# High rows of the split activations at a distance of 448 words, on lines of 256 bytes

### Which function is being tuned?

```python
def _layer(x, cond, lp, ctx, rope):
    sh1, sc1, g1, sh2, sc2, g2 = _modulation(cond, lp['w_ada'], lp['b_ada'])
    h = _rmsnorm(x, lp['norm1_w']) * (1 + sc1) + sh1
    u = h @ lp['w_in']
    ...
    mix = jnp.concatenate([y_ssd, y_ret, y_mla], axis=-1)
    x = x + g1 * (mix @ lp['w_out'])
    h2 = _rmsnorm(x, lp['norm2_w']) * (1 + sc2) + sh2
    a, gt = jnp.split(h2 @ lp['ffn_w1'], 2, axis=-1)
    x = x + g2 * ((jax.nn.silu(a) * gt) @ lp['ffn_w2'])
```

### What was edited?

The high rows get a distance of 448 words (1792 bytes, seven lines of 256 bytes) instead of 388 words (1552 bytes). 32 unused words (128 bytes) are put ahead of them, so that the first begins on such a line. The placeholder of the tensor that shares the memory of the low rows grows with them. No instruction and no transfer is added or left out, and the widths that the instructions read and write stay as they are.

```diff
+ROW = 448
...
         x = sb("x", [P, KD, T])
+        sb("row_line", [P, 32])
 
         with ExitStack() as place:
-            sb("below_squares", [P, KD * TW + KW2 * T], F32, place)
+            sb("below_squares", [P, KD * ROW + KW2 * T], F32, place)
             sq_c = sb("sq_c", [P, KW2, T], F32, place)[:]
-        h_hi, h_lo = sb("h_hi", [P, KD, TW], F32R), sb("h_lo", [P, KD, T], F32R)
+        h_hi, h_lo = sb("h_hi", [P, KD, ROW], F32R), sb("h_lo", [P, KD, T], F32R)
```

### Where does the old version spend its time?

One profiled execution on the slowest core, in us unless ns is written; L12 is line 12 of the kernel. 1 busy time (PEld: TensorE's weight loads), 2 busy tenths in 40 slices (PEclk: granted clock), 3 DMA queues, 4 the chain that ended last, 5 costly groups with the idle time before them and its releaser, 6 DMA issues.

```text
span 1020.8 us, 15786 instructions
## 1 busy us (share of the span) xinstructions
PE 989.5 (97%) x6264; PEld 910.2 (89%) x6264; DVE 729.1 (71%) x1243; ACT 449.4 (44%) x730; POOL 102.8 (10%) x99
## 2 busy tenths in 40 slices
PE   8999999999999999999999999999999999999995
PEld 4798894789999999999999889567999999999995
DVE  5697878878888879657678887896889555553333
ACT  3466556455333333333335665544643333333321
POOL 0003333003000000000001332300200000000000
PEclk9999999999999999999999999999999999999998
DMA  9842246225454554354442234541544333323331
GB/s 384 354 181 98 90 160 235 105 86 225 188 209 163 196 204 192 109 187 156 172 155 84 73 125 165 179 161 42 206 165 164 124 124 123 123 85 121 134 113 62
DMA packets 30681, 158.79 MB, mean 156 GB/s; under 512 B 3424, under 2 KB 4384, under 8 KB 20128
## 3 DMA queue, kind: packets, MB, share of 16 engines
q1 hardware_dynamic: 28896, 145.96, 39.3%
q10 hardware_dynamic: 1728, 12.06, 2.8%
HBM read 155.48 MB, written 2.52 MB: 155 GB/s over the span
## 4 chain that ended last, share of the span: by engine, by line
PE 84%; DVE 8%; ACT 3%; DMA 3%; issue 1%; ACTq 1%; POOL 0%; SPq 0%; DVEq 0%; POOLq 0%
PE ps L527 17%; PE ps L529 17%; PE ps L528 17%; PE ps L520 8%; PE ps L521 8%; PE ps L522 8%; DMA adas<-wada_dram 3%; DVE wlo L1421 2%; DVE v L1605 1%; PE ps L556 1%; ACT whi L1097 1%; PE ps L990 1%; ACTq L1147 1%; PE ps L969 1%; PE ps L788 1%
## 5 line engine op out<-in xcount | busy, mean ns | idle before, releaser
L527 PE MATMUL ps<-h_hi,whi 128*128 128x388 f32 x1040 | 355.7, 342 | 2.7 <-DVE wlo L1421 2.2
L529 PE MATMUL ps<-h_hi,wlo 128*128 128x386 f32 x1040 | 351.6, 338 | 0.0
L528 PE MATMUL ps<-h_lo,whi 128*128 128x384 f32 x1040 | 350.8, 337 | 0.0
L1421 DVE TENSOR_TENSOR wlo<-stage,whi 128x2048 fp32r<-128x2048 f32 (+2 forms) x106 | 219.5, 2071 | 104.0 <-ACT whi L1097 103.0
L1097 ACT ACTIVATE whi<-stage 128x2048 fp32r<-128x2048 f32 (+2 forms) x106 | 184.3, 1739 | 208.3 <-PE ps L529 129.3
L527 PEld LDWEIGHTS ps<-h_hi,whi 128*128 128x128 f32 x1040 | 195.3, 188 | 8.0 <-issue 6.8
L528 PEld LDWEIGHTS ps<-h_lo,whi 128*128 128x128 f32 x1040 | 196.3, 189 | 0.3
L529 PEld LDWEIGHTS ps<-h_hi,wlo 128*128 128x128 f32 x1040 | 195.3, 188 | 0.0
L520 PE MATMUL ps<-hid_hi,whi 128*128 128x384 f32 x352 | 118.4, 336 | 0.0
L522 PE MATMUL ps<-hid_hi,wlo 128*128 128x384 f32 x352 | 118.3, 336 | 0.0
L521 PE MATMUL ps<-hid_lo,whi 128*128 128x384 f32 x352 | 118.3, 336 | 0.0
(11 more groups left out here) (310 smaller groups left out, 1259.4 us busy)
## 6 DMA issues: line engine op xcount, KB each, us to landing
stage<-wf_dram SPq DMA_DIRECT2D x44, 1024.0 KB, 4.8
adas<-wada_dram SPq DMA_DIRECT2D x80, 512.0 KB, 5.8
stage<-wf_dram SPq DMA_DIRECT2D x32, 704.0 KB, 4.0
stage<-win_dram SPq DMA_DIRECT2D x18, 1024.0 KB, 4.8
stage<-wout_dram SPq DMA_DIRECT2D x8, 1024.0 KB, 6.1
adaf<-wada_dram ACTq DMA_DIRECT2D x6, 1024.0 KB, 15.4
small<-small_dram SPq DMA_DIRECT2D x2, 1202.5 KB, 10.8
stage<-win_dram ACTq DMA_DIRECT2D x2, 1024.0 KB, 13.6
```

The costliest lines, as they stand in the source:

```text
L527: mm(ps[0:rows, b, 0:TW], ah, row[:, 0:TW], start=(k == 0), stop=False)
L528: mm(ps[0:rows, b, 0:T], ah, low, start=False, stop=False)
L529: return mm(ps[0:rows, b, 0:TB], al, row[:, 0:TB], start=False, stop=(k == KD - 1))
L1421: tt(wlo[:, g % 2, 0:width], stage[:, g % 2, 0:width], whi[:, g % 2, 0:width].bitcast(F32), ALU.subtract)\
```

### What were the times without the change?

| | |
|---|---|
| median of three runs | 1023.32 us |
| the profiled execution's own time | 1022.65 us |
| span of its profile | 1020.8 us |
| TensorE products, busy | 989.5 us (97%) |
| VectorE, busy | 729.1 us (71%) |
| ScalarE, busy | 449.4 us (44%) |
| TensorE in the chain that ended last | 84% |
| granted TensorE clock, mean | 0.995 of full |
| mean DMA rate | 156 GB/s |

### What happened to the run time?

The edit hardly moved the run time (+0.45%).

The kernel became slower: 1028.7 us (median of eight runs, 1026.93 to 1029.6) against 1023.51 us (1022.67 to 1026.65) of the kernel before, timed beside it. The ratio is 1.0045 with a 95% interval of 1.0036 to 1.0053. The predicted 1022.8 us with its range up to 1026.5 us missed it.

A forecast was written before the change was run, and what follows sets the result against it. The prediction took TensorE as the bound; 0 to 1 ns on each of about 2080 wide products reading high rows gave 0 to 2 us, of which it took 0.5 us off: 1022.8 us, range 1018.0 to 1026.5.

The forecast's parts named there:

- Where the work is bound: Where the change acts: TensorE is the bound, busy for 97% of the span and 84% of the chain of waits.
- The only possible gain is a price for reading a row off a line: TensorE's reads of high rows: only an off-line price could be saved; 0 to 1 ns on about 2080 products, 0 to 2 us.
- The comparison behind that step: At 384 columns, the aligned low row takes 338 ns and the unaligned high row 337 ns.
- The few extra nanoseconds go with the extra columns, which stay: Products of 388, 386 and 384 columns: means of 342, 338 and 337 ns differ by width, which the change keeps.
- No pitch that sets the high rows apart by more than about 1 ns: Steady TensorE stream: twelve triples take 6.33 us, 175.8 ns per product; starts show high rows at most about 1 ns apart.
- The slow side: The 2048-byte step brings high-row reads into step with other engines' accesses: 2080 products 3 ns longer, about 1029.5 us; slower 0.06.

### Why was the prediction wrong?

**The main cause.** A triple is one product of each kind (high weight by high row, high weight by low row, low weight by high row), taken from the start of its first to the start of the next triple's first. The change made the 1040 triples of the input and up projections take 533.3 instead of 528.4 ns on the mean, 5.1 us of the 5.2 us measured. It did so by putting every high row on a line of 256 bytes while the products read 388 and 386 words of it. With the rows returned to their old places (row k at 128 + 16k bytes past a line), at a wider distance still and with everything behind them still moved, the kernel took 1023.33 us, as before. With all rows at the new distance but 128 bytes past a line it took 1023.35 us.

**Where the work is bound: right.** The prediction said that TensorE bounds this stage with almost no idle time. The loss came nearly one for one from the pitch of its products, that is from the time between their starts.

**"The only possible gain is a price for reading a row off a line": the step that failed.** The prediction took the place of a row as something that could only cost when it was off a line, and not cost when it was on one. So it put the price of a start on a line at nothing without a reason; it measured 4.9 ns per triple. On the measured kernels the sign depends on the width. With all products cut to 384 columns, rows on lines gave 1016.3 us and rows at the old places 1020.1 us; at the kernel's 388 and 386 columns they gave 1028.7 and 1023.5 us.

**The comparison behind that step: wrong rows, and too coarse.** The prediction compared an aligned low row with an unaligned high row in the output projection, 338 against 337 ns. Both products read 384 columns there, and the change acts mostly on products of 388 and 386. A duration in the trace is also not the pitch: in the output projection the triples that read the high rows started 526.5 ns apart before and 523.7 ns after (48 uninterrupted triples in each), which the durations, 337 to 338 ns, hardly show.

**"The few extra nanoseconds go with the extra columns, which stay": wrong for rows on lines.** Beside three times 384, the products of a triple read six columns more. At the old places these cost 3.5 ns per triple, 528.4 against 524.9 ns; on lines they cost 12.8 ns, 533.3 against 520.5 ns.

**"No pitch that sets the high rows apart by more than about 1 ns": an average over eight unlike rows.** In the kernel before, each row began 16 bytes further along its line than the one ahead of it, and sorted by row the triples ran from 522.6 to 532.4 ns on the mean. Twelve triples in succession average this away, to 527.5 ns. The spread in the durations of the 388-column product, 334 to 340 ns from 250 to 262 us, hinted at it; after the change every one there took 343 ns.

**The slow side: near in time, wrong in its reason.** The prediction gave 1029.5 us as the strongest slow case, by a clash of accesses after the move by 2048 bytes, and gave a slower outcome a chance of 0.06. The run with the move kept and the old places restored took 1023.33 us, so the move costs nothing that shows, and that 1029.5 us lies near the measured 1028.7 us is luck. The measured ratio, 1.0045, still lies within the 0.5% that the prediction gave 0.80; that is no support for its reasoning, which expected a small gain.

**What stays open.** Why a sequence of reads settles on 520, 526.7 or 533.3 ns is not shown. With all high rows at 128 bytes past a line the steady pitch was 526.7 ns in one stretch and 531 ns in another, and at 224 bytes past it was 533.3 and 526.7 ns, so the row's place is not all that counts. The low rows stayed on lines in every run, so whether a high row's own place counts or its agreement with that of the low row is not shown. Whether 384 columns meet a step or a floor set by the weights is open too.

### What carries over to other kernels?

In a stream of products that bounds a kernel, compare the starts of successive products, sorted by the row that they read, and not the mean duration of a group: here a mean of 528.4 ns hid rows from 522.6 to 532.4 ns per triple. Alignment of a moving operand is worth trying only together with the width that is read; here a start on a line, against the uneven old places, gave 3.8 us with products of 384 columns and cost 5.2 us with products of 388 and 386. Test it by changing the place alone, with everything else kept in place by padding.

### What did the runs show of the hardware?

- The pitch of the triples came in steps. With all high rows at one place on the line, a steady stretch ran at 520.0, 526.7 or 533.3 ns, or repeated a short pattern (524, 533 and 536 ns); the distance of 6.67 ns is 16 cycles at the granted clock of 1.00 (2.4 GHz).
- A stretch kept the pitch that it had settled on. With all high rows 224 bytes past a line, stretches of 112, 94 and 206 triples ran at 526.7 ns and stretches of 78 and 112 at 533.3 ns; the pitch changed only between stretches.
- On rows that start on a line, triples of 384, 376 and 376 columns ran at the same 520.0 ns as triples of three times 384, and the down projection, with rows of 384 words that also start on lines, ran at 520.0 to 520.1 ns in every run. Rows of 384 words in the output projection that start off lines, the high ones 64 bytes past one, took nearly the same, 520.2 ns before and 520.1 ns after.
- The Trainium skill, page "TensorE: Matmul & The Clock Gate", section "Back-to-back issue gap", gives N / 2.4 + 2.5 ns for a single product's gap, an estimate of 162.5 ns at 384 columns, and says that in a stream of loads and products the spacing is set by both. Here it was 520.0 / 3 = 173.3 ns and did not fall from 384 to 376 columns in two of three products, so the trace agrees that the formula alone does not set it; which of the two does, no run here shows.
